# Moving the two gate products from VectorE to GpSimd, and the spatial-mixing matmuls ahead of the next conv input

## The chip, the cores and the metric

The kernel runs on 8 cores of one Trainium2 chip, one batch element per core, with no exchange between cores. The metric is the device time in microseconds of the slowest core. Engine names are those of the profile: PE is TensorE, PEld its weight loads, DVE is VectorE, ACT is ScalarE, POOL is GpSimd, SP is SyncE.

## The reference

One mixer layer over 2048 latent tokens of width 1024, with 256 context tokens that only feed the recurrence. Cut to what matters here:

```python
hn = rmsnorm(h, norm_g) * (1.0 + scale) + shift
xa, ga, u, v, gb = split_proj(hn @ w_in)                 # five slices of 1024 columns
xc = short_conv(xa, conv_w, conv_b)                      # 4 taps
r = sigmoid(xc @ wa + ba); i = sigmoid(xc @ wx + bx)     # by head of 128, both directions
log_a = -8.0 * r * softplus(-lam)
h = scan(exp(log_a), sqrt(-expm1(2.0 * log_a)) * (i * xc))     # forward and backward, summed
mixed = einsum('gpq,bnqgc->bnpgc', w_s, layernorm(gelu(v))) + b_s
y = concat([h * silu(ga), gelu(u) * mixed * silu(gb)])
out = rmsnorm(x + g_x * (y @ w_out), final_g)
```

## The kernel before, in words

The program is written engine by engine; every instruction waits on counting semaphores, and each engine runs its list in order. There are three stages: a front (norm, the v slice of the projection, its layer norm), a loop over 8 heads of 128 channels, and the output projection over 16 token tiles.

In the head loop the channels of a head lie on the 128 partitions and the tokens on the free axis, in two halves of 1024. For head h the engines do this.

- TensorE (`pe_program`, L1001) projects ga, gb and u (`pe_half`, L931), and between their halves the 12 gate pieces g0 to g11 of the recurrence (`pe_gate`, L961). Then come the first two of three pieces of the conv input of head h+1 (`pe_xa`, L920: xa 0 and xa 1), the mixing of head h (`pe_mix`, L947, two halves), and xa 2.
- ScalarE (`act_program`) reads each PSUM result: silu of ga (L442) and gb (`act_gb`, L436, into `sp`, which lies in W16), tanh for the gates (L457), gelu of u (`act_u`, L428, into `gub`); then two exponentials for each direction (L467, L475), the centre tap of the next conv (`act_tap`, L412), and two square roots (L482).
- VectorE (`dve_program`, L757) runs for each head: w for both directions (`dve_w`, L630), the gate products gub = gub * sp for both halves (`dve_gg`, L685), scale and bias of the mixing in PSUM (`dve_mix`, L690) and its product with gub into V (`dve_fin`, L697) for each half, nine conv steps of head h+1 (`dve_conv`, L617), the bf16 copy xcb (L624), which the gates of head h+1 wait for, then u (L636) and the scans (L643 to L650).
- GpSimd (`pool_program`, L311) issues the weight loads (L306, L309) and, once both gate products of head h+1 are done (semaphore v_gg), sums the two directions of head h (`pool_sum`, L391) and multiplies the sum with silu(ga) (`pool_y`, L399), half by half. SyncE stores these halves.

PSUM is four pairs of banks. The lists `HEAD_ALLOC` and `HEAD_FREE` say in which order results take pairs and pairs come free; each result takes the pair that was freed four places earlier, and `pe_free` waits for it.

After head 7 TensorE starts the output: partial sums of five tiles over the mixing channels, the mixing part of four more tiles, and then, once the last products of the recurrence are there (v_y, `dve_y7`, L680), everything else (`pe_out`, L977).

Of the kernel before, what the change touches and what calls it, by code (L numbers as in the profile page):

```python
# [34 lines left out]
def build_nc():  # L35
# [33 lines left out]
    with contextlib.ExitStack() as es:  # L69
# [3 lines left out]
        def sem(name):  # L73
            return es.enter_context(nc.semaphore(name))
# [41 lines left out]
        sp = W16[:, 0:4096].bitcast(F32)  # L116
# [17 lines left out]
        d_yr = sem("d_yr")  # L134
        d_xr = [sem("d_xr%d" % i) for i in range(4)]
        d_out = [sem("d_out%d" % i) for i in range(4)]
        g_idz, g_ident, g_ones, g_negh, g_pad, g_rstd, g_vrs, g_ors, g_hs, g_y = [sem(n) for n in (
            "g_idz", "g_ident", "g_ones", "g_negh", "g_pad", "g_rstd", "g_vrs", "g_ors", "g_hs", "g_y")]
        a_cs, a_cast, a_e1, a_sp, a_ssq, a_xm, a_gv, a_tap, a_u, a_gb, a_ga, a_gate, a_a, a_a2, a_sq, a_pt, a_osq = [sem(n) for n in (
            "a_cs", "a_cast", "a_e1", "a_sp", "a_ssq", "a_xm", "a_gv", "a_tap", "a_u", "a_gb", "a_ga", "a_gate", "a_a", "a_a2", "a_sq", "a_pt", "a_osq")]  # L140
        v_cst, v_csb, v_cast, v_mod, v_gm, v_ms, v_xs, v_xm, v_gx, v_bt, v_bst, v_mv, v_ve, v_vh = [sem(n) for n in (
            "v_cst", "v_csb", "v_cast", "v_mod", "v_gm", "v_ms", "v_xs", "v_xm", "v_gx", "v_bt", "v_bst", "v_mv", "v_ve", "v_vh")]
        v_cv, v_xcb, v_w, v_u, v_h, v_hs, v_y, v_gg, v_mx, v_fin, v_og, v_pg, v_ox, v_oms, v_of = [sem(n) for n in (
            "v_cv", "v_xcb", "v_w", "v_u", "v_h", "v_hs", "v_y", "v_gg", "v_mx", "v_fin", "v_og", "v_pg", "v_ox", "v_oms", "v_of")]
        p_mk, p_mod, p_tr, p_v, p_gx, p_bt, p_xa, p_u, p_gb, p_ga, p_mix, p_gate, p_pt, p_o = [sem(n) for n in (
            "p_mk", "p_mod", "p_tr", "p_v", "p_gx", "p_bt", "p_xa", "p_u", "p_gb", "p_ga", "p_mix", "p_gate", "p_pt", "p_o")]

# [3 lines left out]
        def HEAD_ALLOC(h):  # L151
            g = [("g", h, j) for j in range(12)]
            ga, gb, u, mix = [[(n, h, i) for i in range(2)] for n in ("ga", "gb", "u", "mix")]
            a = [ga[0], ga[1], gb[0], g[0], g[1], gb[1], g[2], g[3], g[4], g[5],
                 g[6], g[7], u[0], g[8], g[9], g[10], u[1], g[11]]
            if h == 7:
                return a + mix
            return a + [("xa", h + 1, 0), ("xa", h + 1, 1)] + mix + [("xa", h + 1, 2)]

        def HEAD_FREE(h):  # L160
            g = [("g", h, j) for j in range(12)]
# [143 lines left out]
        def load_slice(e, slot, col, sem_):  # L305
            e.dma_start(out=k3(wr[:, slot * 1024:(slot + 1) * 1024], 128), in_=winv[:, :, col:col + 128]).then_inc(sem_, 16)  # L306
# [4 lines left out]
        def pool_program(e):  # L311
            e.memset(ident, 0.0).then_inc(g_idz)
            e.wait_ge(g_idz, 1)
            e.affine_select(out=ident, in_=ident, pattern=[[-1, 128]], compare_op=ALU.not_equal,
                            fill=1.0, base=0, channel_multiplier=1).then_inc(g_ident)
            e.memset(ones_b, 1.0).then_inc(g_ones)
            e.memset(der[:, Q_NEGH:Q_NEGH + 1], -0.5).then_inc(g_negh)
            xm3 = k3(xmT[:], XP)
            e.memset(xm3[:, :, 0:1], 0.0).then_inc(g_pad)
            e.memset(xm3[:, :, 1 + C:X0], 0.0).then_inc(g_pad)  # L320
            e.memset(xm3[:, :, X0 + T:XP], 0.0).then_inc(g_pad)
            e.wait_ge(g_negh, 1)
            for t in range(4):
                pool_rstd(e, t)
            e.wait_ge(a_cast, 12)
            e.wait_ge(v_cast, 12)
            e.dma_start(out=wsTb[:], in_=wsT_d[:, :]).then_inc(d_ws, 16)
            load_slice(e, 0, 0, d_rx)
            for s_ in range(9):
                if s_ >= 1 and s_ - 1 != CSLOT:  # L330
                    pool_vrs(e, 2 * xpair(s_ - 1) + 1)
                if s_ <= 6:
                    pool_rstd(e, 2 * s_ + 4)
                    pool_rstd(e, 2 * s_ + 5)
# [12 lines left out]
            pool_vrs(e, 15)
            e.wait_ge(p_xa, 3)
            load_slice(e, 0, 128, d_rx)
            e.wait_ge(p_ga, 2)  # L350
            load_slice(e, 3, 1024 + 128, d_rga)
            e.wait_ge(p_gb, 2)
            load_slice(e, 2, 4096 + 128, d_rgb)
            e.wait_ge(p_u, 2)
            load_slice(e, 1, 2048 + 128, d_ru)
            for h in range(7):
                if h < 6:
                    e.wait_ge(p_gate, 12 * (h + 1))
                    load_wg(e, h + 2)
                    e.wait_ge(p_xa, 3 * (h + 2))  # L360
                    load_slice(e, 0, (h + 2) * 128, d_rx)
                    e.wait_ge(p_ga, 2 * (h + 2))
                    load_slice(e, 3, 1024 + (h + 2) * 128, d_rga)
                if h == 1:
                    e.dma_start(out=k3(W16[:, 4096:8192], 1024), in_=woutv[:, 8:12, :]).then_inc(d_wob[0], 16)
                if 2 <= h <= 4:
                    k0 = (12, 0, 4)[h - 2]
                    e.dma_start(out=k3(wo16_d[:, (h - 2) * 4096:(h - 1) * 4096], 1024), in_=woutv[:, k0:k0 + 4, :]).then_inc(d_wc[h - 2], 16)
                if h < 6:
                    e.wait_ge(p_gb, 2 * (h + 2))  # L370
                    load_slice(e, 2, 4096 + (h + 2) * 128, d_rgb)
                    e.wait_ge(p_u, 2 * (h + 2))
                    load_slice(e, 1, 2048 + (h + 2) * 128, d_ru)
                e.wait_ge(v_gg, 2 * h + 4)
                for i in range(2):
                    pool_sum(e, h, i)
                    pool_y(e, h, i)
            for tg in range(16):
                so = 64 + (tg % 4) * 4
                e.wait_ge(v_oms, tg + 1)  # L380
                e.tensor_tensor(out=st3[:, so + 2:so + 3], in0=st3[:, so + 1:so + 2], in1=der[:, Q_NEGH:Q_NEGH + 1], op=ALU.pow).then_inc(g_ors)
# [48 lines left out]
        def act_gb(e, h, i):  # L430
            e.wait_ge(p_gb, 2 * h + i + 1)
            if h == 0:
                e.wait_ge(p_v, 16)
            else:
                e.wait_ge(v_gg, 2 * h + i - 1)
            e.activation(out=sp[:, i * 1024:(i + 1) * 1024], in_=pslice(fpair("gb", h, i), 1024), func=AF.Silu).then_inc(a_gb)  # L436

        def act_ga(e, h, i):
# [240 lines left out]
            e.wait_ge(a_ga, 16)  # L679
            e.tensor_tensor(out=yh, in0=ti2[:, c0:c1], in1=yh, op=ALU.mult).then_inc(v_y)  # L680

        def dve_gg(e, h, i):
            e.wait_ge(a_gb, 2 * h + i + 1)
            e.wait_ge(a_u, 2 * h + i + 1)
            e.tensor_tensor(out=gub[:, i * 1024:(i + 1) * 1024], in0=gub[:, i * 1024:(i + 1) * 1024], in1=sp[:, i * 1024:(i + 1) * 1024], op=ALU.mult).then_inc(v_gg)  # L685

        def dve_mix(e, h, i):
            f = pslice(fpair("mix", h, i), 1024).rearrange("p (n c) -> p n c", c=128)
# [4 lines left out]
        def dve_fin(e, h, i):  # L693
            f = pslice(fpair("mix", h, i), 1024)
            e.wait_ge(v_mx, 2 * h + i + 1)
            e.wait_ge(v_gg, 2 * h + i + 1)
            e.tensor_tensor(out=V[:, h * T + i * 1024:h * T + (i + 1) * 1024], in0=f, in1=gub[:, i * 1024:(i + 1) * 1024], op=ALU.mult).then_inc(v_fin)  # L697

        def dve_bn(e, n):
# [57 lines left out]
        def dve_program(e):  # L757
# [75 lines left out]
            for h in range(8):  # L833
                s = 2 * h
                dve_w(e, s)
                dve_w(e, s + 1)
                dve_gg(e, h, 0)
                dve_gg(e, h, 1)
                dve_mix(e, h, 0)
                dve_fin(e, h, 0)  # L840
                dve_mix(e, h, 1)
                dve_fin(e, h, 1)
                if h < 7:
                    dve_conv(e, h + 1, 0)
                    dve_conv(e, h + 1, 1)
                    dve_conv(e, h + 1, 2)
                    dve_cast(e, h + 1)
                    dve_u(e, s)
                    dve_u(e, s + 1)
                    dve_scan(e, s)  # L850
                    dve_scan(e, s + 1)
# [149 lines left out]
        def pe_program(e):  # L1001
            e.wait_ge(g_ident, 1)
            e.wait_ge(a_cs, 1)
            for k in range(8):
                if k == 7:
                    pe_tr(e, 0)
                i = pe_mod(e, k)
# [38 lines left out]
            for h in range(8):  # L1046
# [18 lines left out]
                pe_half(e, "u", h, 1, 0, 1, d_ru)  # L1065
                pe_gate(e, h, 11)
                pe_half(e, "u", h, 1, 1, 1, d_ru).then_inc(p_u)
                if h < 7:
                    pe_xa(e, h + 1, 0)
                    pe_xa(e, h + 1, 1)  # L1070
                if h == 0:
                    e.wait_ge(v_vh, 16)
                pe_mix(e, h, 0)
                pe_mix(e, h, 1)
                if h < 7:
                    pe_xa(e, h + 1, 2)
            sgu = [8, 9, 10, 11, 12, 13, 14]
            lru = [0, 1, 2, 3, 4, 5, 6, 7]
            e.wait_ge(d_wob[0], 16)
# [77 lines left out]
```

## Time and profile before

| what | us |
|---|---|
| median of 3 runs | 572.17 (571.61 to 572.26) |
| profiled execution, its own time | 569.89 |
| its span, slowest core (566.0 to 568.4 over the cores) | 568.4 |
| PE busy | 477.1 (84%) |
| DVE busy | 453.6 (80%) |
| ACT busy | 386.0 (68%) |
| POOL busy | 135.3 (24%) |

The heads take the stretch from about 144 us to 443 us of the span; the output follows to the end. In the timeline one line is a run of like instructions, and the bracket at its end is the idle time of the engine ahead of it and what ended that. Times of consecutive instructions overlap by about 0.1 us, so steps are best read from start to start.

### The profile page before, as it was taken

What the parts mean: (1) busy time and instruction counts of PE and PEld (TensorE: products, weight loads), DVE (VectorE), ACT (ScalarE), POOL (GpSimd) and SP (SyncE); (2) the same over time, 40 slices, a digit from 0 to 9 for tenths busy, and PEclk for the clock granted to TensorE, in tenths of its full rate; (3) what the DMA queues carried; (4) which work ended last, traced back from release to release, by engine and by line L of the source; (5) the groups of instructions that cost most, each with busy time, mean ns of one, the idle gap of its engine ahead of it and who ended that gap; (6) DMA issues with size and microseconds to landing.
All of it is one profiled execution on the core that took longest, in us unless ns stands there. A gap on an engine that the chain in (4) does not pass through costs nothing.

```text
span 568.4 us, 7679 instructions; the slowest of 8 cores (566.0 to 568.4 us)
## 1 busy us (share of the span) xinstructions
PE 477.1 (84%) x2456; PEld 235.9 (41%) x2498; DVE 453.6 (80%) x455; ACT 386.0 (68%) x391; POOL 135.3 (24%) x135
## 2 busy tenths in 40 slices
PE   0136995998998998889989989979898899999992
PEld 0133554554444444344444443434443344444441
DVE  1234797687446999999999999999999978778784
ACT  2446775543389999989899899999898960212211
POOL 0001352221101117117145062071150320100101
PEclk9997898999998999998999999989999899999997
DMA  8999899520323432924844828716200692566642
GB/s 236 324 336 310 235 166 192 77 21 1 37 20 28 38 29 51 125 29 65 87 45 71 106 39 98 77 42 58 25 37 1 198 334 97 186 193 203 196 149 111
DMA packets 56199, 66.38 MB, mean 117 GB/s; under 512 B 40416, under 2 KB 40416, under 8 KB 54752
## 3 DMA queue, kind: packets, MB, share of 16 engines
q0 software_dynamic: 40800, 15.99, 27.5%
q1 hardware_dynamic: 15360, 49.89, 26.6%
q8 instruction: 21, 0.34, 0.3%
q14 instruction: 18, 0.15, 0.1%
HBM read 70.33 MB, written 14.68 MB: 150 GB/s over the span
## 4 chain that ended last, share of the span: by engine, by line
PE 65%; DVE 16%; issue 8%; DMA 6%; ACT 4%; DVEq 0%; SPq 0%; POOLq 0%; POOL 0%; ACTq 0%
PE ps L931 22%; PE ps L977 19%; PE ps L920 8%; PE ps L910 8%; DMA V<-ada_w 5%; PE ps L961 5%; DVE xc L617 5%; PE ps L990 2%; DVE ps L690 2%; DVE ti L630 2%; ACT ti L457 2%; DMA xmT<-wo 1%; DVE st L704 1%; DVE gub L685 1%; DVE V L697 1%
## 5 line engine op out<-in xcount | busy, mean ns | idle before, releaser
L931 PE MATMUL ps<-xmT,wr 128*128 128x512 bf16 x752 | 172.5, 378 | 5.2 <-ACT ti L457 4.2
L931 PEld LDWEIGHTS ps<-xmT,wr 128*128 128x128 bf16 x768 | 73.6, 97 | 94.8 <-issue 9.9
L920 PE MATMUL ps<-xmT,wr 128*128 128x388 bf16 x384 | 72.2, 348 | 19.2 <-DVE V L697 19.2
L617 DVE SCALAR_TENSOR_TENSOR xc<-ps,par,xc 128x770 f32<-128x770 f32 x72 | 72.1, 1017 | 5.0
L910 PE MATMUL ps<-W,xmT 128*128 128x512 bf16 x248 | 60.9, 403 | 11.2 <-ACT W L510 8.6
L306 POOL DMA_DIRECT2D wr<-w_in x32 | 31.6, 987 | 159.6 <-PE ps L931 148.0
L920 PEld LDWEIGHTS ps<-xmT,wr 128*128 128x128 bf16 x384 | 38.9, 102 | 50.1 <-issue 26.5
L630 DVE SCALAR_TENSOR_TENSOR ti<-ti,xc 128x2307 f32<-128x2307 f32 x16 | 40.2, 2548 | 11.1 <-ACT ti L457 11.1
L391 POOL TENSOR_TENSOR ti<-ti 128x1024 f32<-128x1024 f32 x14 | 33.1, 2365 | 57.2 <-DVE gub L685 57.2
L910 PEld LDWEIGHTS ps<-W,xmT 128*128 128x128 bf16 x256 | 26.2, 103 | 43.2 <-issue 18.4
L961 PE MATMUL ps<-xcb,wg 128*128 128x512 bf16 (+1 forms) x153 | 39.9, 357 | 5.0 <-ACT W L436 2.8
L636 DVE TENSOR_TENSOR ti<-ti,tr 128x2307 f32<-128x2307 f32 x16 | 40.4, 2562 | 3.8 <-ACT tr L482 3.8
L457 ACT ACTIVATE tr<-ps,der 128x1024 f32<-128x1024 f32 (+1 forms) x48 | 40.5, 909 | 0.0
L457 ACT ACTIVATE ti<-ps,der 128x1024 f32<-128x1024 f32 (+1 forms) x48 | 39.8, 911 | 0.0
L607 ACT ACTIVATE gub<-tr 128x1024 f32<-128x1024 f32 x8 | 8.5, 1057 | 45.9 <-DVE tr L874 45.9
L475 ACT ACTIVATE tr<-tr,der 128x2307 f32<-128x2307 f32 x16 | 37.0, 2312 | 1.5
L977 PE MATMUL ps<-xmT,V 128*128 128x512 bf16 x119 | 34.9, 392 | 3.1 <-DMA xmT<-wo 2.5
L467 ACT ACTIVATE a<-tr,der 128x2307 f32<-128x2307 f32 x16 | 36.9, 2306 | 0.1
L645 DVE TENSOR_TENSOR_SCAN ti<-a,ti 128x2048 f32<-128x2048 f32 x8 | 35.9, 4484 | 0.8
L420 ACT ACTIVATE gv<-ps 128x1024 f32<-128x1024 f32 x16 | 16.4, 1025 | 27.2 <-PE ps L910 27.0
L482 ACT ACTIVATE tr<-tr 128x2307 f32<-128x2307 f32 x16 | 33.3, 2120 | 0.1
L977 PE MATMUL ps<-xmT 128*128 128x512 bf16 x128 | 32.8, 379 | 0.0
(109 smaller groups left out, 745.4 us busy)
## 6 DMA issues: line engine op xcount, KB each, us to landing
V<-ada_w SPq DMA_DIRECT2D x8, 1024.0 KB, 14.2
xin<-x SPq DMA_DIRECT2D x16, 512.0 KB, 12.6
wr<-w_in POOLq DMA_DIRECT2D x32, 256.0 KB, 6.2
out<-tr SPq DMA_DIRECT2D x16, 512.0 KB, 3.6
V<-w_in SPq DMA_DIRECT2D x4, 1024.0 KB, 14.0
gub<-x SPq DMA_DIRECT2D x8, 512.0 KB, 4.6
a<-x SPq DMA_DIRECT2D x8, 512.0 KB, 4.8
yspill<-ystg SPq DMA_DIRECT2D x12, 256.0 KB, 2.0
```

Of the source, the lines that this page charges most:

```text
L457: e.activation(out=dst[:, c0:c1], in_=pslice(fpair("g", h, j), c1 - c0), func=AF.Tanh, scale=0.5, bias=der[:, hbo + col:hbo + col + 1]).th ...
L467: e.activation(out=a[:, 0:NV], in_=tr[:, 0:NV], func=AF.Exp, scale=der[:, Q_CH + col:Q_CH + col + 1], bias=der[:, Q_CH + col:Q_CH + col + ...
L475: e.activation(out=tr[:, 0:NV], in_=tr[:, 0:NV], func=AF.Exp, scale=der[:, Q_CL + col:Q_CL + col + 1], bias=der[:, Q_CL + col:Q_CL + col + ...
L617: e.scalar_tensor_tensor(out=xcp, in0=src[:, :, tp:tp + 385], scalar=par[:, P_CW + h * 4 + tp:P_CW + h * 4 + tp + 1], in1=xcp, op0=ALU.mul ...
L630: e.scalar_tensor_tensor(out=ti[:, 0:NV], in0=ti[:, 0:NV], scalar=1.0, in1=xc[:, 0:NV], op0=ALU.add, op1=ALU.mult).then_inc(v_w)
L636: e.tensor_tensor(out=ti[:, 0:NV], in0=ti[:, 0:NV], in1=trs[s % 2][:, 0:NV], op=ALU.mult).then_inc(v_u)
L645: e.tensor_tensor_scan(out=ti[:, XO:NV], data0=a[:, XO:NV], data1=ti[:, XO:NV], initial=ti[:, C - 1:C], op0=ALU.mult, op1=ALU.add).then_in ...
L910: i = e.matmul(pslice(c + hf * 512, 512), lhsT=xmT[:, k * XP + o:k * XP + o + 128], rhs=W16[:, k * 1024 + hf * 512:k * 1024 + (hf + 1) * 5 ...
L920: m = e.matmul(pslice(c + b * 512, 388), lhsT=wr[:, k * 128:(k + 1) * 128], rhs=xmT[:, k * XP + o:k * XP + o + 388], start=(k == 0), stop= ...
L931: m = e.matmul(pslice(c + b * 512, 512), lhsT=wr[:, slot * 1024 + k * 128:slot * 1024 + (k + 1) * 128], rhs=xmT[:, k * XP + o:k * XP + o + ...
L961: m = e.matmul(pslice(c + q0 - c0, q1 - q0), lhsT=wg2[:, wo:wo + 128], rhs=xcb[:, q0:q1], start=True, stop=True)
L977: m = e.matmul(pslice(c + hf * 512, 512), lhsT=lt, rhs=wo[:, hf * 512:(hf + 1) * 512], start=(first and kc == kcs[0]), stop=(last and kc = ...
```

## The change

The two gate products of a head leave VectorE's list and stand in GpSimd's list, after a wait for both w of that head and ahead of the sums of the head before. For head 0 they stand ahead of GpSimd's loop, after the four weight loads. On VectorE the order becomes mix 0, mix 1, fin 0, fin 1, where fin now waits for GpSimd's semaphore g_gg. On TensorE both halves of the mixing move ahead of all three pieces of the next conv input, and `HEAD_ALLOC` follows.

```diff
             if h == 7:
                 return a + mix
-            return a + [("xa", h + 1, 0), ("xa", h + 1, 1)] + mix + [("xa", h + 1, 2)]
+            return a + mix + [("xa", h + 1, i) for i in range(3)]
...
             e.wait_ge(p_u, 2)
             load_slice(e, 1, 2048 + 128, d_ru)
+            pool_gg(e, 0, 0)
+            pool_gg(e, 0, 1)
             for h in range(7):
...
-                e.wait_ge(v_gg, 2 * h + 4)
+                e.wait_ge(v_w, 2 * h + 4)
+                pool_gg(e, h + 1, 0)
+                pool_gg(e, h + 1, 1)
                 for i in range(2):
                     pool_sum(e, h, i)
                     pool_y(e, h, i)
...
-                e.wait_ge(v_gg, 2 * h + i - 1)
+                e.wait_ge(g_gg, 2 * h + i - 1)
...
-        def dve_gg(e, h, i):
+        def pool_gg(e, h, i):
             e.wait_ge(a_gb, 2 * h + i + 1)
             e.wait_ge(a_u, 2 * h + i + 1)
-            e.tensor_tensor(out=gub[:, i * 1024:(i + 1) * 1024], in0=gub[:, i * 1024:(i + 1) * 1024], in1=sp[:, i * 1024:(i + 1) * 1024], op=ALU.mult).then_inc(v_gg)
+            e.tensor_tensor(out=gub[:, i * 1024:(i + 1) * 1024], in0=gub[:, i * 1024:(i + 1) * 1024], in1=sp[:, i * 1024:(i + 1) * 1024], op=ALU.mult).then_inc(g_gg)
...
             e.wait_ge(v_mx, 2 * h + i + 1)
-            e.wait_ge(v_gg, 2 * h + i + 1)
+            e.wait_ge(g_gg, 2 * h + i + 1)
...
                 dve_w(e, s + 1)
-                dve_gg(e, h, 0)
-                dve_gg(e, h, 1)
                 dve_mix(e, h, 0)
+                dve_mix(e, h, 1)
                 dve_fin(e, h, 0)
-                dve_mix(e, h, 1)
                 dve_fin(e, h, 1)
...
-                if h < 7:
-                    pe_xa(e, h + 1, 0)
-                    pe_xa(e, h + 1, 1)
                 if h == 0:
                     e.wait_ge(v_vh, 16)
                 pe_mix(e, h, 0)
                 pe_mix(e, h, 1)
                 if h < 7:
-                    pe_xa(e, h + 1, 2)
+                    for i in range(3):
+                        pe_xa(e, h + 1, i)
```

TensorE at the end of a middle head before, with the semaphores that each row waits for (L931 is u, L920 the conv input, L947 the mixing; the L931 rows at the end are ga of the next head):

```order
 L931 MATMUL ps<-xmT,wr 128x512 x8
 L920 MATMUL ps<-xmT,wr 128x388 [waits a_gate,d_rx]
 L920 MATMUL ps<-xmT,wr 128x388 x15
 L920 MATMUL ps<-xmT,wr 128x388 [waits a_gate,d_rx]
 L920 MATMUL ps<-xmT,wr 128x388 x15
 L947 MATMUL ps<-wsTb,V 128x128 [waits a_gate]
 L947 MATMUL ps<-wsTb,V 128x128 x7
 L947 MATMUL ps<-wsTb,V 128x128 [waits a_u]
 L947 MATMUL ps<-wsTb,V 128x128 x7
 L920 MATMUL ps<-xmT,wr 128x388 [waits v_fin,d_rx]
 L920 MATMUL ps<-xmT,wr 128x388 x15
 L931 MATMUL ps<-xmT,wr 128x512 [waits v_fin,d_rga]
```

The same place of the changed kernel, whose lines stand two further on (L933 is u, L949 the mixing, L922 the conv input):

```order
 L933 MATMUL ps<-xmT,wr 128x512 x8
 L949 MATMUL ps<-wsTb,V 128x128 [waits v_vh,a_gate]
 L949 MATMUL ps<-wsTb,V 128x128 x7
 L949 MATMUL ps<-wsTb,V 128x128 [waits a_gate]
 L949 MATMUL ps<-wsTb,V 128x128 x7
 L922 MATMUL ps<-xmT,wr 128x388 [waits a_gate,d_rx]
 L922 MATMUL ps<-xmT,wr 128x388 x15
 L922 MATMUL ps<-xmT,wr 128x388 [waits a_u,d_rx]
 L922 MATMUL ps<-xmT,wr 128x388 x15
 L922 MATMUL ps<-xmT,wr 128x388 [waits v_fin,d_rx]
 L922 MATMUL ps<-xmT,wr 128x388 x15
 L933 MATMUL ps<-xmT,wr 128x512 [waits v_fin,d_rga]
```

The mixing now waits for gate pieces alone, xa 1 waits for the gelu of u, and xa 2 still waits for fin.

GpSimd from a head's last weight load to the next head's first one, of the changed kernel (L689 is the gate product, L395 the sum, L403 the product with silu(ga), L309 and L306 loads):

```order
 L306 DMA wr<-w_in 128x8x128 [waits p_u]
 L689 TENSOR_TENSOR gub<-gub,W 128x1024 [waits v_w,a_gb,a_u]
 L689 TENSOR_TENSOR gub<-gub,W 128x1024 [waits a_gb,a_u]
 L395 TENSOR_TENSOR ti<-ti 128x1024 [waits v_h]
 L403 TENSOR_TENSOR ystg<-ti,ystg 128x1024 [waits g_hs,a_ga]
 L395 TENSOR_TENSOR ti<-ti 128x1024 [waits v_h]
 L403 TENSOR_TENSOR ystg<-ti,ystg 128x1024 [waits g_hs,a_ga]
 L309 DMA wg<-wg 128x4x128 [waits p_gate]
 L306 DMA wr<-w_in 128x8x128 [waits p_xa]
```

Before, the two L689 rows are absent and the first sum waits for v_gg, VectorE's products, in place of v_w.

## Rows read from the trace of the kernel before

**Rows 1.** The page, busy time, share of the span and instructions of each engine.

```profile
PE 477.1 (84%) x2456; PEld 235.9 (41%) x2498; DVE 453.6 (80%) x455; ACT 386.0 (68%) x391; POOL 135.3 (24%) x135
```

**Rows 2.** Timeline of VectorE over one head cycle: start, length, instruction, idle before.

```profile
324.79 5.01 DVE L630 SCALAR_TENSOR_TENSOR ti<-ti,xc 128x2307 f32<-128x2307 f32 x2
329.72 2.35 DVE L685 TENSOR_TENSOR gub<-gub,W 128x1024 f32<-128x1024 f32 x2
332.18 1.29 DVE L690 SCALAR_TENSOR_TENSOR ps<-ps,par,Bt 128x1024 f32<-128x1024 f32 x1
333.64 1.23 DVE L697 TENSOR_TENSOR V<-ps,gub 128x1024 bf16<-128x1024 f32 x1 [0.17 <-DVE ps L690]
...
337.38 9.61 DVE L617 SCALAR_TENSOR_TENSOR xc<-ps,par,xc 128x770 f32<-128x770 f32 x9
347.16 1.36 DVE L624 CAST xcb<-xc 128x2307 bf16<-128x2307 f32 x1 [0.17 <-DVE xc L617]
...
363.74 5.01 DVE L630 SCALAR_TENSOR_TENSOR ti<-ti,xc 128x2307 f32<-128x2307 f32 x2
```

**Rows 3.** Timeline of ScalarE in the same cycle.

```profile
326.50 1.02 ACT L428 ACTIVATE gub<-ps 128x1024 f32<-128x1024 f32 x1
...
333.46 0.97 ACT L412 ACTIVATE xc<-ps,par 128x770 f32<-128x770 f32 x1
...
338.94 1.86 ACT L412 ACTIVATE xc<-ps,par 128x770 f32<-128x770 f32 x2
...
349.39 1.03 ACT L436 ACTIVATE W<-ps 128x1024 f32<-128x1024 f32 x1
...
354.06 1.03 ACT L436 ACTIVATE W<-ps 128x1024 f32<-128x1024 f32 x1 [0.26 <-PE ps L931]
```

**Rows 4.** Timeline of ScalarE, the table load ahead of u's first gelu, head 0.

```profile
165.73 1.28 ACT L428 ACT_TABLE_LOAD   x1 [1.29 <-PE ps L931]
```

**Rows 5.** Timeline of ScalarE, the same place in heads 6 and 7, and gb between.

```profile
399.87 1.28 ACT L428 ACT_TABLE_LOAD   x1 [1.29 <-PE ps L931]
...
432.12 1.02 ACT L436 ACTIVATE W<-ps 128x1024 f32<-128x1024 f32 x1 [0.33 <-PE ps L931]
...
438.26 1.28 ACT L428 ACT_TABLE_LOAD   x1 [1.29 <-PE ps L931]
```

**Rows 6.** Waits: engine, line, what it waited for; us in total, times, longest.

```profile
ACT L428 <- PE ps L931: 10.3, 8, 1.3
```

**Rows 7.** Timeline of TensorE, the cycle of rows 2.

```profile
335.12 2.79 PE L920 MATMUL ps<-xmT,wr 128*128 128x388 bf16 x16 [2.62 <-DVE V L697]
337.97 10.31 PE L931 MATMUL ps<-xmT,wr 128*128 128x512 bf16 x47
348.89 1.02 PE L961 MATMUL ps<-xcb,wg 128*128 128x512 bf16 x3 [0.61 <-DVE xcb L624]
```

**Rows 8.** Timeline of TensorE, xa 2 one head later.

```profile
373.88 4.47 PE L920 MATMUL ps<-xmT,wr 128*128 128x388 bf16 x16 [3.04 <-DVE V L697]
```

**Rows 9.** Windows there: stretch, length, PE busy and count, granted clock, DMA.

```profile
374.00:376.00 2.00, 2.00 (x8) 0.53 0.00 0
```

**Rows 10.** Timeline of GpSimd, a sum, and the last product with silu(ga).

```profile
410.54 2.35 POOL L391 TENSOR_TENSOR ti<-ti 128x1024 f32<-128x1024 f32 x1 [4.54 <-DVE gub L685]
...
456.37 2.00 POOL L399 TENSOR_TENSOR ystg<-ti,ystg 128x1024 bf16<-128x1024 f32 x1 [0.20 <-POOL ti L391]
```

**Rows 11.** Timeline of VectorE after the last head: u of head 7, and its last products.

```profile
458.07 2.71 DVE L636 TENSOR_TENSOR ti<-ti,tr 128x2307 f32<-128x2307 f32 x1 [3.80 <-ACT tr L482]
...
466.09 2.54 DVE L636 TENSOR_TENSOR ti<-ti,tr 128x2307 f32<-128x2307 f32 x1
...
473.46 1.22 DVE L680 TENSOR_TENSOR ystg<-ti,ystg 128x1024 bf16<-128x1024 f32 x1 [0.17 <-DVE ti L673]
```

**Rows 12.** Timeline of TensorE at the first matmuls that need those products.

```profile
474.16 1.04 PE L977 MATMUL ps<-xmT,V 128*128 128x512 bf16 x4
475.04 1.02 PE L977 MATMUL ps<-xmT 128*128 128x512 bf16 x4
```

More of the change, by code:

```diff
@@ L136, in build_nc @@
         d_out = [sem("d_out%d" % i) for i in range(4)]
-        g_idz, g_ident, g_ones, g_negh, g_pad, g_rstd, g_vrs, g_ors, g_hs, g_y = [sem(n) for n in (
-            "g_idz", "g_ident", "g_ones", "g_negh", "g_pad", "g_rstd", "g_vrs", "g_ors", "g_hs", "g_y")]
+        g_idz, g_ident, g_ones, g_negh, g_pad, g_rstd, g_vrs, g_ors, g_hs, g_y, g_gg = [sem(n) for n in (
+            "g_idz", "g_ident", "g_ones", "g_negh", "g_pad", "g_rstd", "g_vrs", "g_ors", "g_hs", "g_y", "g_gg")]
         a_cs, a_cast, a_e1, a_sp, a_ssq, a_xm, a_gv, a_tap, a_u, a_gb, a_ga, a_gate, a_a, a_a2, a_sq, a_pt, a_osq = [sem(n) for n in (
@@ L142, in build_nc @@
             "v_cst", "v_csb", "v_cast", "v_mod", "v_gm", "v_ms", "v_xs", "v_xm", "v_gx", "v_bt", "v_bst", "v_mv", "v_ve", "v_vh")]
-        v_cv, v_xcb, v_w, v_u, v_h, v_hs, v_y, v_gg, v_mx, v_fin, v_og, v_pg, v_ox, v_oms, v_of = [sem(n) for n in (
-            "v_cv", "v_xcb", "v_w", "v_u", "v_h", "v_hs", "v_y", "v_gg", "v_mx", "v_fin", "v_og", "v_pg", "v_ox", "v_oms", "v_of")]
+        v_cv, v_xcb, v_w, v_u, v_h, v_hs, v_y, v_mx, v_fin, v_og, v_pg, v_ox, v_oms, v_of = [sem(n) for n in (
+            "v_cv", "v_xcb", "v_w", "v_u", "v_h", "v_hs", "v_y", "v_mx", "v_fin", "v_og", "v_pg", "v_ox", "v_oms", "v_of")]
         p_mk, p_mod, p_tr, p_v, p_gx, p_bt, p_xa, p_u, p_gb, p_ga, p_mix, p_gate, p_pt, p_o = [sem(n) for n in (
```

## The prediction

> **What bounds the kernel now.** I read the busy shares first [rows 1]: TensorE 84%, VectorE 80%, ScalarE 68%, GpSimd 24%. No engine is full over the whole span, so a share decides nothing and the head loop has to be read by itself. The timeline of VectorE there is full [rows 2]: from the start of one head's w (324.79) to the next (363.74) are **38.95 us**, and the only idle times are steps of 0.17 between an instruction and the one that needs its result. VectorE sets the pitch of the heads.
>
> The next limit is close. From head 0 to head 7 the table load ahead of u's first gelu moves from 165.73 to 438.26 [rows 4, 5]: seven cycles, 38.93 each, VectorE's pitch. ScalarE's own pitch can be read from the last of them: 399.87 to 438.26 is 38.39, with one wait of 0.33 for gb's second half in it [rows 5], so **38.06** without it. I count the 1.29 us that it waits ahead of u's gelu to the floor, because that wait is the same in all eight heads (10.3 in total, longest 1.3 [rows 6]): TensorE starts u only when ScalarE has freed a PSUM pair, and the change leaves that order alone. TensorE is third: a 2.62 us hole ahead of xa 2, which waits for fin, and 0.61 ahead of the gates, which wait for xcb [rows 7].
>
> **VectorE, per head.** I count from the start of w.
> - Removed: the two gate products, 329.72 to 332.18 = 2.46 us from start to start [rows 2]. With mix 0, mix 1, fin 0, fin 1 the two waits of 0.17 go too. If GpSimd's products cost VectorE nothing, the cycle would lose 2.46 + 0.34 = 2.80.
> - Added: fin waits for GpSimd. The nearest price is GpSimd's sum, also two f32 inputs and one f32 output of 128x1024: 2.35 us, and it started 0.2 us after the VectorE product that it waited for [rows 10]. So the first product runs from 4.93 + 0.2 = 5.15 to 7.5, the second to 9.85. VectorE meanwhile does both mix (4.93 to about 7.4), fin 0 at 7.7, and then stands until fin 1 at about 10.05, which ends at 11.25. Before, the conv began at 337.38 - 324.79 = 12.59 [rows 2]. **The gain is 1.35 us a head, not 2.80**; the VectorE cycle becomes 38.95 - 1.35 = 37.60.
>
> That the sums ran beside mix, fin and conv at 2.35, while mix (1.29) and fin (1.23) kept their lengths [rows 2, 10], says that neither side pays for the overlap. Bounds of a product: 2.00, GpSimd's quickest full row [rows 10], which would bring fin 1 0.7 earlier; above, no row gives an end, and the last rival prices a product of 3.5. I take 2.35, the row of the same form.
>
> **ScalarE takes over.** 37.60 is less than 38.06, so VectorE stops setting the pitch, and its remaining 0.46 turns into a wait of the second conv piece for its tap. To see that nothing else is late I count from the end of u's second gelu, T = 326.50 + 1.02 = 327.52; w begins 2.73 before it [rows 2, 3]. Taps 1 and 2 end at T + 12.35 and T + 13.28 [rows 3]. The first conv piece ends at -2.7 + 11.25 + 3.2 = T + 11.8, so the second starts with its tap at T + 12.4, and two pieces (2/3 of 9.78) and the copy (1.36) end at about T + 20.4. TensorE starts gates at T + 20.7, and gb's second half, 354.06 - 348.89 = 5.17 later [rows 3, 7], is there at T + 25.9. ScalarE asks for it at 354.06 - 0.26 - 327.52 = T + 26.3. The wait of 0.26 to 0.45 at this place goes.
>
> **TensorE's new order.** Before, xa 0, xa 1 and the mixing were done at 335.12 - 2.62 = 332.50, T + 5.0 [rows 7]. In the new order the same work ends there with xa 1 last; the mixing, ahead of two pieces of 2.7, is done near T - 0.4, before VectorE wants it at T + 2.2, and xa 0 near T + 2.3. Tap 0 is taken at 333.46 - 327.52 = T + 5.9 [rows 3]: still covered; if that cover went, each us late would be a us on ScalarE. xa 2 starts after fin 0, now near T + 6.5 where it was T + 7.6, so ga and gb's first half (337.97 to 348.28 [rows 7]) end near T + 19.7, before xcb. One thing spoils this in some heads: after the hole the granted clock falls. One head later xa 2 took 4.47 where it took 2.79, after 3.04 idle, and the window shows 0.53, the 1.2 GHz level [rows 8, 9]. Then the gates start at about T + 21.4, 0.7 later than above, and gb's second half comes some 0.4 after ScalarE asks. Before, four of seven heads were like that. The hole shrinks from 2.6 to some 1.5 us, so I take two or three: 7 cycles x (38.93 - 38.06) = 6.1, less 2.5 x 0.4 = 1.0, is **5.1 us** off the loop.
>
> Head 0 is a case of its own, since VectorE idles there; the mixing ahead of xa and fin without its wait help there too, and its part lies in the seven cycles.
>
> **GpSimd's queue.** Its sums and products follow 2 x 2.35 after w instead of after VectorE's 2.46, so they and the two loads behind them (the gate weights and conv-input weights of the head after next) come 2.4 us later. What they feed is needed most of a head later; and the two sums and products (2 x 4.55) end near T + 16.2, before the copy and u from T + 18.9 on. No cost there.
>
> **The end of the loop.** Here something comes due. Sums and products of head 6 ended at 458.37 (456.37 + 2.00 [rows 10]), as u of head 7 began at 458.07 [rows 11]. Everything moves ahead by 5.1, but these only by 5.1 - 2.4, so the last sum ends and the last product (2.00) runs just when u should. Where the two overlapped by 0.30, u took 2.71 instead of 2.54 [rows 10, 11]: 0.17. From that u the chain of scans runs to the last product of VectorE, which ended at 474.68 [rows 11], and the TensorE matmuls that need it began at once, inside the run that starts at 474.16 [rows 12]: the slack is about 0.1. TensorE is full from there to the end, so a delay of VectorE there is a delay of the kernel. Its bounds are 0 and 2.0, a whole GpSimd product; at the row's ratio, 0.17 for 0.30, two us of overlap cost 1.1. I take **1.5**, above the ratio because the row caught only the tail of the product. The Trainium skill (SBUF — State Buffer, Who interferes with whom) states that a VectorE instruction with two SBUF inputs and a GpSimd instruction that reads SBUF take turns, the later one waiting for the whole of the other; by it the delay would be the full 2.0 and the time 0.5 us longer. The 0.17 for 0.30 neither shows nor excludes that.
>
> **Sum.** The profiled execution of before took 569.89; 5.1 - 1.5 = 3.6 less is 566.3. It stands 2.3 below the median of the runs, 572.17, so for a median I forecast **568.6 us**. About 0.2%, 1.1 us, is what a measurement of this kernel can tell from no change.
>
> **Rivals.**
> - *The whole product is paid at the end.* u or a scan behind it stands for all 2.00 us of GpSimd's last product [rows 10], so 5.1 - 2.0 = 3.1 off: 569.1. For: u and product are due within 1 us of each other. Against: only 0.17 of 0.30 was seen.
> - *All heads fast, nothing lost at the end.* The smaller hole keeps TensorE at 2.4 GHz and GpSimd's last product doesn't meet u. For: three of seven heads were fast after 2.6 us of idle. Against: the 0.17. 572.17 - 6.1 = 566.1.
> - *The gain is swallowed.* TensorE now idles elsewhere, ahead of the gates, where 0.61 may become over 1 us. If the clock falls there, about 1.7 us (4.47 - 2.79 [rows 7, 8]) lands on the gate stretch, which ScalarE waits for; in three heads of seven that is 5.1, all of it: about 572. Against: no idle of 0.61 had that effect.
> - *GpSimd's product is slower beside VectorE than the sum was, and the result is slower than before.* Place: fin 1 waits for it in all eight heads. With g us each, the VectorE cycle is 37.60 + 2 (g - 2.35). Above 2.6 it passes ScalarE's floor (0.46 of slack for two products), at 3.0 it is 38.9 as before, and with the loss at the end the kernel is slower from about 2.9. At 3.5 it is 39.9: 7 x 0.97 + 1.5 = 8 more, 580. Against: the sum is the same form beside the same instructions. For: its operands are in other tensors, gub and W, and VectorE's fin reads gub meanwhile.
>
> **How the numbers follow.** Forecast 0.32, with its own range 566.5 to 570.7 (none to four slow heads; 0 to 2.0 at the end); whole product 0.20; all fast 0.20; swallowed 0.17; slower 0.11. Range 565.4 to 572.8: from under the all-fast case to over the swallowed one, leaving out the slower rival and a little below. Faster by over 0.2% (under 571.0): the first three and a quarter of the swallowed case, 0.76; within 0.2%: 0.13; slower: 0.11.
>
> **What would show it.** In the changed profile: GpSimd products of 2.3 to 2.4 us; fin 1 with an idle of 1 to 1.3 us ahead of it that GpSimd ends; the second conv piece waiting for its tap; table loads ahead of u 38.1 to 38.4 apart, still with 1.29 each; xa 2 starting about 1 us sooner after u; and TensorE idle by 1 to 2 us where the last products of the recurrence are due. A pitch over 38.8, products over 2.9 or clock dips in the gate stretch would make it wrong.

## The result, and the profile after

The median went from 572.21 to 568.63 us; the ratio is 0.994, with an interval of 0.9925 to 0.9954. The profiled execution took 568.19 (569.89 before), its span 566.7 (568.4).

| span, us | before | after | change |
|---|---|---|---|
| up to u's gelu of head 0 | 165.73 | 166.58 | +0.85 |
| heads, 7 cycles | 272.53 | 268.54 | -3.99 |
| from there to the end | 130.14 | 131.58 | +1.44 |

The first line is the front, which the change doesn't touch; over the cores it ends at 163.2 to 165.7 before and at 164.7 to 166.6 after. The other two lines hold on every core: the heads take 272.3 to 273.5 before and 268.3 to 268.6 after, the rest 130.0 to 130.8 and 131.5 to 131.9. So the profiles show 2.55 us for the change. The medians differ by 3.58. The 1.0 between the two is not explained by the profiles, which are single executions: that of before was 2.3 under its median, that of after 0.4.

The heads first. Timeline of ScalarE in the changed kernel, the table load ahead of u's gelu in heads 0, 6 and 7, and the second half of gb in head 7 (as [rows 4, 5]):

```profile
166.58 1.28 ACT L432 ACT_TABLE_LOAD   x1 [1.29 <-PE ps L933]
...
396.78 1.28 ACT L432 ACT_TABLE_LOAD   x1 [1.29 <-PE ps L933]
428.97 1.02 ACT L440 ACTIVATE W<-ps 128x1024 f32<-128x1024 f32 x1 [0.27 <-PE ps L933]
435.12 1.28 ACT L432 ACT_TABLE_LOAD   x1 [1.29 <-PE ps L933]
```

268.54 / 7 is 38.36 us a cycle, which is called the pitch below; six cycles take 38.32 to 38.34, one 38.58. The 1.29 is still there, and so is a wait for gb's second half: 0.27 in six heads, 0.46 in head 0 and in head 5, behind a slow xa 2 (below).

VectorE over one cycle (as [rows 2]; L694 is mix, L701 fin, L621 the conv, of which the last row is the second and third piece):

```profile
361.20 5.01 DVE L634 SCALAR_TENSOR_TENSOR ti<-ti,xc 128x2307 f32<-128x2307 f32 x2
366.12 2.48 DVE L694 SCALAR_TENSOR_TENSOR ps<-ps,par,Bt 128x1024 f32<-128x1024 f32 x2
368.95 1.23 DVE L701 TENSOR_TENSOR V<-ps,gub 128x1024 bf16<-128x1024 f32 x1 [0.35 <-POOL gub L689]
371.26 1.22 DVE L701 TENSOR_TENSOR V<-ps,gub 128x1024 bf16<-128x1024 f32 x1 [1.09 <-POOL gub L689]
372.40 3.26 DVE L621 SCALAR_TENSOR_TENSOR xc<-ps,par,xc 128x770 f32<-128x770 f32 x3
376.60 6.44 DVE L621 SCALAR_TENSOR_TENSOR xc<-ps,par,xc 128x770 f32<-128x770 f32 x6 [0.93 <-ACT xc L416]
```

fin waits 0.35 and 1.09 for GpSimd, the second conv piece 0.93 for its tap (0.65 to 0.67 in the usual cycle): VectorE is no longer full. TensorE in heads 3 and 4 and in the last cycle (as [rows 7, 8]; L922 is xa 2, L963 the first gate, L933 the second half of gb):

```profile
293.78 2.80 PE L922 MATMUL ps<-xmT,wr 128*128 128x388 bf16 x16 [1.60 <-DVE V L701]
...
332.47 4.08 PE L922 MATMUL ps<-xmT,wr 128*128 128x388 bf16 x16 [1.97 <-DVE V L701]
...
423.27 1.02 PE L963 MATMUL ps<-xcb,wg 128*128 128x512 bf16 x4 [1.09 <-DVE xcb L628]
424.66 1.89 PE L933 MATMUL ps<-xmT,wr 128*128 128x512 bf16 x8 [0.37 <-ACT ystg L446]
```

The hole, TensorE's idle time ahead of xa 2, is mostly 1.6 us where it was 2.62. One xa 2 of this core, at 332.47, fell to 1.2 GHz (granted clock 0.57 from 333.4 to 336.4) where four did before; such a fall is called a dip below. The gates keep the full clock behind their wait of 1.09: 1.02 for four matmuls, at a granted clock of 1.00. The last line is a wait that the prediction had not counted: gb's second half stands 0.37 until ScalarE has read ga, whose PSUM pair it takes. It does so in six of seven cycles.

The end. GpSimd's last product with silu(ga), then VectorE's u of head 7 and the scans, then TensorE's first matmul that needs their result (as [rows 10 to 12]):

```profile
455.12 4.23 POOL L403 TENSOR_TENSOR ystg<-ti,ystg 128x1024 bf16<-128x1024 f32 x1 [0.20 <-POOL ti L395]
```

```profile
454.92 2.56 DVE L640 TENSOR_TENSOR ti<-ti,tr 128x2307 f32<-128x2307 f32 x1 [5.53 <-ACT tr L486]
457.59 2.30 DVE L647 TENSOR_TENSOR_SCAN ti<-a,ti 128x256 f32<-128x256 f32 x1
460.00 4.48 DVE L649 TENSOR_TENSOR_SCAN ti<-a,ti 128x2048 f32<-128x2048 f32 x1
```

```profile
473.13 0.38 PE L979 MATMUL ps<-xmT,V 128*128 128x512 bf16 x1 [0.89 <-DVE ystg L684]
```

u began first and kept its 2.56. The product, 2.00 us of work, took 4.23: it stood until u was over. Then the scan of 256, 0.69 in other heads, took 2.30: it stood 1.61, about until the product was over. TensorE waits 0.89 at the end of that chain. Its first matmul there starts 38.0 us after the table load of head 7 on all eight cores, whether their output weights landed 9.5 or 11.8 us after that load: it is the chain that sets the end.

### The profile page after: what moved, and what is told of

It is laid out like the page before. It is cut to its first block, busy times and chain, and to the rows that moved or that the text cites. A ratio compares the mean times of both kernels' runs of the same rounds, so it can differ in the third digit from the quotient of the medians.

```text
span 566.7 us, 7721 instructions; the slowest of 8 cores (565.0 to 566.7 us)
## 1 busy us (share of the span) xinstructions
PE 476.7 (84%) x2498; PEld 232.8 (41%) x2498; DVE 437.0 (77%) x439; ACT 385.5 (68%) x391; POOL 175.5 (31%) x151
## 4 chain that ended last, share of the span: by engine, by line
PE 52%; DVE 14%; ACT 12%; issue 11%; DMA 7%; POOL 3%; DVEq 0%; POOLq 0%; ACTq 0%; SPq 0%
PE ps L933 21%; PE ps L979 15%; PE ps L912 6%; DMA V<-ada_w 5%; PE ps L922 4%; PE ps L963 3%; DVE ti L634 3%; POOL gub L689 3%; DMA V<-w_in 2%; ACT ystg L446 2%; ACT a L471 2%; PE ps L992 2%; DVE st L708 2%; DVE xc L621 1%; ACT tr L486 1%
## 5 line engine op out<-in xcount | busy, mean ns | idle before, releaser
L933 PE MATMUL ps<-xmT,wr 128*128 128x512 bf16 x768 | 175.2, 378 | 7.9 <-ACT ti L461 4.2
L933 PEld LDWEIGHTS ps<-xmT,wr 128*128 128x128 bf16 x768 | 73.3, 97 | 100.3 <-issue 17.0
L621 DVE SCALAR_TENSOR_TENSOR xc<-ps,par,xc 128x770 f32<-128x770 f32 x72 | 72.7, 1018 | 11.9 <-ACT xc L416 6.5
L922 PE MATMUL ps<-xmT,wr 128*128 128x388 bf16 x384 | 67.1, 332 | 9.8 <-DVE V L701 9.8
L306 POOL DMA_DIRECT2D wr<-w_in x32 | 29.4, 922 | 137.7 <-PE ps L933 135.2
L922 PEld LDWEIGHTS ps<-xmT,wr 128*128 128x128 bf16 x384 | 37.0, 98 | 37.0 <-issue 13.0
L689 POOL TENSOR_TENSOR gub<-gub,W 128x1024 f32<-128x1024 f32 x16 | 37.5, 2360 | 38.6 <-DVE ti L634 38.6
L634 DVE SCALAR_TENSOR_TENSOR ti<-ti,xc 128x2307 f32<-128x2307 f32 x16 | 40.2, 2548 | 11.1 <-ACT ti L461 11.1
L963 PE MATMUL ps<-xcb,wg 128*128 128x512 bf16 (+1 forms) x160 | 40.2, 357 | 9.6 <-DVE xcb L628 6.7
L979 PE MATMUL ps<-xmT,V 128*128 128x512 bf16 x128 | 36.7, 392 | 3.9 <-DMA xmT<-wo 3.0
L385 POOL TENSOR_TENSOR st<-st,der 128x1 f32<-128x1 f32 x16 | 8.8, 548 | 94.2 <-DVE st L882 94.2
```

The source lines that it names most:

```text
L621: e.scalar_tensor_tensor(out=xcp, in0=src[:, :, tp:tp + 385], scalar=par[:, P_CW + h * 4 + tp:P_CW + h * 4 + tp + 1], in1=xcp, op0=ALU.mul ...
L634: e.scalar_tensor_tensor(out=ti[:, 0:NV], in0=ti[:, 0:NV], scalar=1.0, in1=xc[:, 0:NV], op0=ALU.add, op1=ALU.mult).then_inc(v_w)
L922: m = e.matmul(pslice(c + b * 512, 388), lhsT=wr[:, k * 128:(k + 1) * 128], rhs=xmT[:, k * XP + o:k * XP + o + 388], start=(k == 0), stop= ...
L933: m = e.matmul(pslice(c + b * 512, 512), lhsT=wr[:, slot * 1024 + k * 128:slot * 1024 + (k + 1) * 128], rhs=xmT[:, k * XP + o:k * XP + o + ...
L963: m = e.matmul(pslice(c + q0 - c0, q1 - q0), lhsT=wg2[:, wo:wo + 128], rhs=xcb[:, q0:q1], start=True, stop=True)
L979: m = e.matmul(pslice(c + hf * 512, 512), lhsT=lt, rhs=wo[:, hf * 512:(hf + 1) * 512], start=(first and kc == kcs[0]), stop=(last and kc = ...
```

## The experiments

Ratios are to the kernel before on the same chip, with their intervals; cycles are seven, from u's gelu of head 0 to that of head 7 on the profiled core.

**The two halves apart.** e1_pe_order_only keeps the products on VectorE:

```diff
                 dve_w(e, s + 1)
                 dve_gg(e, h, 0)
                 dve_gg(e, h, 1)
                 dve_mix(e, h, 0)
+                dve_mix(e, h, 1)
                 dve_fin(e, h, 0)
-                dve_mix(e, h, 1)
                 dve_fin(e, h, 1)
...
-                if h < 7:
-                    pe_xa(e, h + 1, 0)
-                    pe_xa(e, h + 1, 1)
                 pe_mix(e, h, 0)
                 pe_mix(e, h, 1)
                 if h < 7:
-                    pe_xa(e, h + 1, 2)
+                    for i in range(3):
+                        pe_xa(e, h + 1, i)
```

> Half of the change: mixing ahead of the conv input and the order mix, mix, fin, fin, while both gate products stay on VectorE. Theory (VectorE is the bound while it holds the products, and only the two steps of 0.17 us go): its cycle falls from 38.95 to about 38.6, seven heads give 2 to 2.5 us, nothing is lost at the end, 569.9 or ratio 0.996. Rival A (the whole gain comes from moving the products): pitch 38.9, 572.2, ratio 1.000. Rival B (the order on TensorE is what gives the gain, by the shorter hole ahead of xa 2 and the faster clock): pitch 38.3, 568.2, ratio 0.993.

e2_products_only is the changed kernel with TensorE's old order:

```diff
-            return a + mix + [("xa", h + 1, i) for i in range(3)]
+            return a + [("xa", h + 1, 0), ("xa", h + 1, 1)] + mix + [("xa", h + 1, 2)]
...
+                if h < 7:
+                    pe_xa(e, h + 1, 0)
+                    pe_xa(e, h + 1, 1)
                 pe_mix(e, h, 0)
                 pe_mix(e, h, 1)
                 if h < 7:
-                    for i in range(3):
-                        pe_xa(e, h + 1, i)
+                    pe_xa(e, h + 1, 2)
```

> The other half: both products on GpSimd and mix, mix, fin, fin, while TensorE keeps xa 0 and xa 1 ahead of the mixing. Theory: the mixing results are there near T + 5 instead of T - 0.4, so VectorE waits for them after w, fin comes about 1 us later than in the changed kernel, xa 2 and gb with it, and ScalarE waits for gb; pitch 38.7 to 39.0, plus 1.4 at the end: 572 to 574, ratio 0.999 to 1.003. Rival (the order on TensorE does not matter): pitch 38.36, 568.6, ratio 0.994.

Both came out slower than before: e1 1.0055 (1.0026 to 1.0084), e2 1.0143 (1.0119 to 1.0168). My expectation for e1 had no such case, and that for e2 ended at 1.003. TensorE in e1, two xa 2, and ScalarE's third tap after the second of them:

```profile
217.24 2.79 PE L920 MATMUL ps<-xmT,wr 128*128 128x388 bf16 x16 [3.43 <-DVE V L697]
...
255.80 4.47 PE L920 MATMUL ps<-xmT,wr 128*128 128x388 bf16 x16 [3.62 <-DVE V L697]
```

```profile
260.37 1.00 ACT L412 ACTIVATE xc<-ps,par 128x770 f32<-128x770 f32 x1 [0.78 <-PE ps L920]
```

With mix, mix, fin, fin behind two products on VectorE, the first fin, which xa 2 waits for, comes later, not sooner: holes of 3.4 to 3.8 us in four heads (1.6 and 1.7 in the two others, each behind a dip). In three of the four the clock fell (granted clock 0.57 to 0.65 over the xa 2 behind them), and ScalarE then waited for the tap (0.78) and for gb. The heads took 274.06 us, 1.5 more than before. e2 has the mixing late; VectorE and TensorE there, one head:

```profile
374.23 2.48 DVE L694 SCALAR_TENSOR_TENSOR ps<-ps,par,Bt 128x1024 f32<-128x1024 f32 x2 [4.09 <-PE ps L949]
```

```profile
378.09 5.33 PE L922 MATMUL ps<-xmT,wr 128*128 128x388 bf16 x16 [3.54 <-DVE V L701]
```

VectorE has given the products away and stands 4.09 for the mixing; the hole is 3.5 us in every head and xa 2 falls to 1.2 GHz in six of seven (granted clock 0.50 in the row shown). The heads take 281.22, a pitch of 40.2 where I expected 38.7 to 39.0; the other cores have four to six falls and 277.6 to 281.0. Each half alone lengthens the hole; only both together shorten it. So the hole and its clock weigh more than the prediction gave them.

**The hole filled.** To keep the clock and leave the order alone, matmuls of 124 columns, whose results are not used, go into the hole, into columns of xa 1's PSUM pair that nobody reads; the last of them signals xa 1. e7 is the kernel before with 30 of them:

```diff
+        def pe_fill(e, h, n):
+            c = fpair("xa", h, 1)
+            for k in range(n):
+                m = e.matmul(pslice(c + (k % 2) * 512 + 388, 124), lhsT=wr[:, (k % 8) * 128:(k % 8 + 1) * 128], rhs=xmT[:, 0:124],
+                         start=True, stop=True, skip_group_check=True)
+            m.then_inc(p_xa)
...
                 if h < 7:
+                    pe_fill(e, h + 1, 30)
                     pe_xa(e, h + 1, 2)
```

> The kernel before, with 30 matmuls of 124 columns ahead of xa 2, about 1.65 us of the 2.62 us hole, into PSUM columns that nobody reads. Theory (VectorE's full cycle of 38.95 holds the heads before; the clock dips only shift who waits): xa 2 takes 2.8 in nearly all heads, the pitch stays 38.9, ratio 1.000. Rival (the dips are what costs, the change gains by shortening the hole): pitch 38.33, 4 us less, ratio 0.993.

e8 is e1 with 45 of them at the same place:

```diff
+                    pe_fill(e, h + 1, 45)
                     pe_xa(e, h + 1, 2)
```

> The new order alone (products on VectorE), which came out slower than before, with 45 such matmuls in its 3.4 us hole. Theory (its loss is the longer hole and the clock that falls behind it; with the clock kept, VectorE's cycle of 38.6 holds): xa 2 takes 2.8, pitch 38.6, 2.3 us less than before, ratio 0.996. Rival (the order costs something else): still 1.003 to 1.006.

e7, TensorE's last xa 2 and ScalarE's table loads of heads 0 and 7:

```profile
412.89 2.80 PE L920 MATMUL ps<-xmT,wr 128*128 128x388 bf16 x16 [1.42 <-DVE V L697]
```

```profile
166.77 1.28 ACT L428 ACT_TABLE_LOAD   x1 [1.29 <-PE ps L932]
...
437.97 1.28 ACT L428 ACT_TABLE_LOAD   x1 [1.29 <-PE ps L932]
```

All seven xa 2 take 2.79 or 2.80, and the pitch is 271.20 / 7 = 38.74, not 38.33; ratio 0.9982 (0.997 to 0.9994). xa 2 still starts when fin is over, so what the fillers change is the clock (1.00 over all heads). VectorE is full there, with no idle but steps of 0.17 in five of its six cycles from w to w, each 38.75 or 38.76; two of the six of before had a wait of 0.38 for the mixing in them. So before, VectorE did hold the heads: with no dip left they give 1.3 us, not 4. e8 in the same two views:

```profile
413.48 2.80 PE L920 MATMUL ps<-xmT,wr 128*128 128x388 bf16 x16 [1.28 <-DVE V L697]
```

```profile
168.57 1.28 ACT L428 ACT_TABLE_LOAD   x1 [1.29 <-PE ps L932]
...
437.80 1.28 ACT L428 ACT_TABLE_LOAD   x1 [1.29 <-PE ps L932]
```

No dips, 269.23 / 7 = 38.46, ratio 0.9941 (0.9926 to 0.9956). e1's loss was the clock behind the longer hole, as the theory had it. The pitch is 0.28 under e7's, about the two steps of 0.17 that the new order saves; it ended 0.14 lower than expected, as 38.95 was too high to start from. e8 has the ratio of the change with both products still on VectorE: its heads take 0.7 us more, but nothing is lost at the end, which takes 129.9 to 130.5 over its cores.

**What holds the heads now.** e4 leaves the products out, so that silu(gb) is computed and not used:

```diff
-                pool_gg(e, h + 1, 0)
-                pool_gg(e, h + 1, 1)
...
-            e.wait_ge(g_gg, 2 * h + i + 1)
+            e.wait_ge(a_u, 2 * h + i + 1)
```

> The changed kernel with both gate products of every head left out, so silu(gb) does not enter the output. Theory (with the products on GpSimd the heads are held by ScalarE and TensorE, and fin's wait for GpSimd is covered): the pitch stays 38.32 to 38.36, VectorE's wait for the second conv piece's tap grows from 0.65 to about 2; GpSimd's sums are 4.7 us earlier, so nothing is lost behind the heads: 567.2, ratio 0.992. Rival (VectorE's waits for GpSimd still set the pitch): 37.9 or less, 563.5, ratio 0.986.

ScalarE's table loads of heads 0 and 7, and VectorE's usual wait for the tap:

```profile
165.91 1.28 ACT L428 ACT_TABLE_LOAD   x1 [1.29 <-PE ps L929]
...
434.18 1.28 ACT L428 ACT_TABLE_LOAD   x1 [1.29 <-PE ps L929]
```

```profile
375.67 6.45 DVE L617 SCALAR_TENSOR_TENSOR xc<-ps,par,xc 128x770 f32<-128x770 f32 x6 [2.22 <-ACT xc L412]
```

268.27 / 7 = 38.32: taking the products away altogether buys nothing more in the heads, only a longer wait (2.22). Ratio 0.9922 (0.9892 to 0.9953). e5 leaves out work of ScalarE instead, the second exponential of the backward direction:

```diff
                 act_a(e, h, 1)
-                act_a2(e, h, 1)
```

> The changed kernel without the second exponential of the backward direction, 2.31 us less on ScalarE in each head; the backward recurrence then gets a wrong input scale. Theory (ScalarE with its waits on TensorE sets the pitch at 38.32, VectorE's cycle of 37.6 is next): the pitch falls to 37.6 to 37.7, not by 2.31; the heads give 4.5 to 5 us more, 564, ratio 0.986. Rival A (VectorE or TensorE sets the pitch): pitch 38.3, ratio 0.994. Rival B (ScalarE alone, with nothing close behind): pitch 36.0, 16 us less.

```profile
165.45 1.28 ACT L432 ACT_TABLE_LOAD   x1 [1.29 <-PE ps L935]
...
429.40 1.28 ACT L432 ACT_TABLE_LOAD   x1 [1.29 <-PE ps L935]
```

263.95 / 7 = 37.71, ratio 0.9884 (0.9855 to 0.9912): ScalarE was the bound. The mean holds a first cycle of 35.92; behind it VectorE holds, at 37.91 to 37.95 from w to w, so only 0.4 of the 2.31 us is gained in a cycle. Its conv and copy xcb in one head:

```profile
253.63 9.61 DVE L623 SCALAR_TENSOR_TENSOR xc<-ps,par,xc 128x770 f32<-128x770 f32 x9
263.41 1.74 DVE L630 CAST xcb<-xc 128x2307 bf16<-128x2307 f32 x1 [0.17 <-DVE xc L623]
```

The conv no longer waits for a tap after head 0, and fin still waits 0.35 and 1.1 for GpSimd. The prediction had worked out 37.60 for VectorE; four of seven copies take 1.73 to 1.76 here, where those before took 1.36 to 1.57, which is about the difference. Why is open. The end grew: u and the scan of head 7 take 4.5 and 2.3 on every core, and from the table load on 131.1 to 133.9 us pass.

**The end.** In e3 and e6 a table says which products VectorE makes; GpSimd then waits for them ahead of its own list. e3 gives it those of head 7, e6 the first half of every head:

```diff
-        def pool_gg(e, h, i):
+        def pool_gg(e, h, i, dve=False):
+            if ((h, i) in ON_DVE) != dve:
+                return
...
                 dve_w(e, s + 1)
+                pool_gg(e, h, 0, True)
+                pool_gg(e, h, 1, True)
                 dve_mix(e, h, 0)
```

> The changed kernel with the two products of head 7 back on VectorE, so that GpSimd's last product ends before u of head 7 begins. Theory (the 1.44 us that the stretch behind the heads grew by come from that product meeting u and the scan): GpSimd's last product takes 2.00 again, the scan of 256 takes 0.69, TensorE's wait of 0.89 for the last products of the recurrence goes, and the span is 0.9 to 1.4 us shorter than in the changed kernel: 567.4, ratio 0.992. Rival (the longer end is TensorE's later start, whose weights landed 0.46 later): no change, 568.6, ratio 0.994.

> The changed kernel with the first product of every head on VectorE and only the second on GpSimd. Theory (heads are bound by ScalarE and TensorE, with VectorE some 0.65 us free in a cycle): fin of the second half no longer waits, VectorE's conv starts some 0.4 us earlier in its cycle, but the pitch stays 38.32 to 38.4; at the end GpSimd is 2.36 us earlier and the meeting with u goes: 567.4, ratio 0.992. Rival (VectorE is still the bound in some way): pitch under 38.1, 565.5, ratio 0.988. Rival B (the product's 1.23 us on VectorE hurts): pitch over 38.7, 571.

e3, GpSimd's last product, and u and the scan of 256:

```profile
452.08 1.99 POOL L413 TENSOR_TENSOR ystg<-ti,ystg 128x1024 bf16<-128x1024 f32 x1 [0.20 <-POOL ti L405]
```

```profile
454.32 2.56 DVE L650 TENSOR_TENSOR ti<-ti,tr 128x2307 f32<-128x2307 f32 x1 [4.88 <-ACT tr L496]
456.99 0.69 DVE L657 TENSOR_TENSOR_SCAN ti<-a,ti 128x256 f32<-128x256 f32 x1
```

The product ends at 454.07, before u; product, u and scan have their usual lengths. Ratio 0.9922 (0.99 to 0.9944). From the table load of head 7 the end takes 565.1 - 434.51 = 130.6 on this core, 1.0 less than the 131.6 of the changed kernel, and 129.9 to 130.7 over the cores, as before (130.0 to 130.8). TensorE on core 0, whose table load is at 433.25:

```profile
469.67 0.38 PE L993 MATMUL ps<-xmT,V 128*128 128x512 bf16 x1 [0.38 <-DVE ystg L694]
```

That is 36.4 us after the load, and the same on the five cores of e3 that wait there; in the changed kernel it is 38.0 on all eight. The 1.6 between them is what the scan stood. On the other three cores, the profiled one among them, TensorE doesn't wait for the chain. Their output weights land 11.3 to 11.6 us after the load, TensorE waits 2.5 to 2.8 for them, and its granted clock is 0.53 to 0.58 over the 3.4 us behind that wait; core 3 waits 2.87 there, keeps 1.00, and is among the five. So the rival, later weights, accounts for the 0.4 of the 1.44 that this core keeps, together with the dip behind them, and not for the growth: the weights land 9.4 to 12.0 us after the load, whatever the kernel.

e6: 0.9966 (0.9951 to 0.9981), between my theory and the rival that had it slower. Its heads took 269.61, 38.52 a cycle: fin no longer waits for GpSimd, but it stands behind a product on VectorE, the holes are 2.3 to 2.5 us in four heads, and in two of them the clock fell. And at the end the two still meet:

```profile
454.37 2.00 POOL L413 TENSOR_TENSOR ystg<-ti,ystg 128x1024 bf16<-128x1024 f32 x1 [0.20 <-POOL ti L405]
```

```profile
455.35 3.44 DVE L650 TENSOR_TENSOR ti<-ti,tr 128x2307 f32<-128x2307 f32 x1 [6.02 <-ACT tr L496]
```

Here the product was first, and u stood 0.9 for it; TensorE's wait for the chain ends 37.3 us after the table load, on all cores.

**Side by side on one chip**, the changed kernel (e10), e3's kernel (e11), and that with fillers in its hole (e9):

```diff
+                    pe_fill(e, h + 1, 12)
                     pe_xa(e, h + 1, 2)
```

> The changed kernel itself, beside the next two on one chip: ratio 0.994, pitch 38.3, TensorE's wait of about 0.9 for the last products of the recurrence.

> The changed kernel with head 7's two products on VectorE, beside it. Theory (the meeting of GpSimd's last product with u and the scan costs 1.0 to 1.4 us): 1.0 to 1.4 us less than the changed kernel on the same chip, ratio 0.992. Rival (the first comparison was the chip): within 0.4 us of it.

> The same with 12 matmuls of 124 columns, about 0.65 us, in the hole of 1.6 us ahead of xa 2. Theory (in most cores one head's xa 2 still falls to 1.2 GHz and costs 0.25 us; ScalarE holds the rest): no dip, pitch 38.32 in every cycle, 0.2 us less, within the noise: ratio 0.992. Rival (the hole still holds the heads): 2 us less.

In this order 0.9955 (0.9926 to 0.9984), 0.9923 (0.99 to 0.9947) and 0.9938 (0.9913 to 0.9963). The pitch of e10 and e9 is 38.33; e10's TensorE waits 0.55 for the chain of head 7. The intervals overlap, so that e3's kernel beats the change rests on two equal ratios and on the profiles: from the table load of head 7 to the end, e10 takes 131.5 to 131.7 us over its cores, e11 129.9 to 130.5. The fillers add nothing that the ratios show.

## Why the prediction came out as it did

The time was met (568.6 forecast, 568.63 measured), but that it was met to 0.03 is luck. By its own terms the profile of after should have been 3.6 us under that of before; heads and end gave 2.55, as two terms were off in size, one by 1.8 and one by 0.7 the other way. The medians fell by 1.0 more than that.

- **VectorE as the bound before**: right. e7 shows it by itself, though its free cycle is 38.75, not the 38.95 of the cycle that I chose; the two products take 2.46 from start to start there and 2.27 in e7. "38.93 each" is a mean: single cycles, from u's gelu to u's gelu, took 38.33 to 39.66.
- **GpSimd's product at the price of the sum**: right, 2.36 us against 2.35. fin 1 waits 1.09 as worked out, and the conv starts 11.20 us after w, where 12.59 - 1.35 = 11.24 was due.
- **ScalarE takes over**: right in kind (e4, e5), but the floor was mis-sized: "so **38.06** without it" and "The wait of 0.26 to 0.45 at this place goes." It stays at 0.27, because TensorE may start gb's second half only when ScalarE has read ga's; the floor is 38.32. That is 7 x 0.26 = 1.8 us too much. The loop is read from the rows of both engines; no run took it away.
- **Dips of the clock**: I took two or three heads at 0.4 each; it was one at 0.26 on the profiled core and none or one on the others. The sum of both terms: 5.1 forecast, 4.0 measured. The cause that I gave, the shorter hole, holds, but I treated it as a correction, and e1 and e2, in which the hole grew, lost to the kernel before. The rival that had the clock fall ahead of the gates did not come true, though TensorE now waits over 1 us there.
- **The meeting at the end**: 1.5 forecast, 1.44 measured, and 1.6 on the chain itself. It is in the place forecast, with another victim: not u but the product, and then the scan. The lengths fit a wait for the rest of the other instruction, less 0.13 to 0.15. The product began 2.36 before u was over and stood 2.23; the scan began 1.76 before the product was over and stood 1.61; in e6 u began 1.02 before and stood 0.88. The row of before, 0.17 for 0.30, is on the same line, so it was no ratio, and my lower price of 1.1 for two us of overlap had nothing behind it. The Trainium skill (SBUF — State Buffer, Who interferes with whom) has the later of the two wait for the whole of the other. The four lengths agree, but for the 0.13 to 0.15.
- The forecast's own range, 566.5 to 570.7, does not follow from its terms: none to four slow heads and 0 to 2.0 at the end give 566.1 to 569.7.

## What to carry to other kernels

When the full engine is relieved, work out the next floor from every wait of the engines that take over, the PSUM pairs of `pe_free` among them; a wait that looks like slack can be the other half of a loop. Test the halves of a change apart: here each lost alone, because what counted was how long TensorE stood ahead of xa 2 and at what clock it came back. The new order with the hole filled (e8) got the ratio of the whole change and moved no product at all. And where GpSimd takes elementwise work, look at where its last piece ends: the same move that pays in a loop can run into VectorE's two-input instructions behind it, and the last turn may be better left where it was (e3, 0.9922).

## What was not expected of the hardware

The length of a hole alone doesn't tell at which clock TensorE works behind it. In e6 xa 2 took 4.47 after 2.30 us of idle in one head (217.17) and 2.79 after 2.30 and 2.29 in two others; after 1.97 it took 4.08 in the changed kernel, after 1.96 it took 2.80 in e10. In e1 it took 2.79 after 3.43 and 4.47 after 3.62. What decides it is open.
